# Attention masks and the first conv tap from GpSimd to VectorE, h scalings between the q evictions, x squares and roots a chunk earlier

**Profile.** The page is one execution under the profiler, slowest core; times in us unless marked ns, Lnnn a source line. Parts: engine busy times, 40 slices in busy tenths (PEclk is TensorE's granted clock), DMA queues, the critical chain, the costliest instruction groups (busy, mean ns, idle before and its releaser), DMA issues.

```text
span 1767.0 us, 29092 instructions; the slowest of 8 cores (1761.8 to 1767.0 us)
## 1 busy us (share of the span) xinstructions
PE 1695.2 (96%) x8394; PEld 780.3 (44%) x8506; DVE 942.1 (53%) x1256; ACT 796.4 (45%) x1596; POOL 595.6 (34%) x964
## 2 busy tenths in 40 slices
PE   4999999999999999989999999999999999999998
PEld 2444444444444444434444444444444444444443
DVE  1535354453535445353773855738647476474672
ACT  3545454544546454452652534515435254253451
POOL 3323333222323223244341433414324244242341
PEclk9999999999999999999999999999999999999999
DMA  9941020202102020159951012011120120201201
GB/s 168 188 109 44 31 89 25 96 19 67 38 34 85 24 96 22 51 82 178 224 99 70 31 37 84 2 60 60 34 87 1 54 67 25 94 3 48 72 1 49
DMA packets 43323, 116.97 MB, mean 66 GB/s; under 512 B 3488, under 2 KB 3616, under 8 KB 43168
## 3 DMA queue, kind: packets, MB, share of 16 engines
q1 hardware_dynamic: 27552, 84.69, 14.2%
q0 software_dynamic: 15616, 30.41, 11.2%
HBM read 103.55 MB, written 41.94 MB: 82 GB/s over the span
## 4 chain that ended last, share of the span: by engine, by line
PE 83%; issue 5%; ACT 4%; DVE 3%; POOL 2%; DMA 2%; ACTq 0%; POOLq 0%; SPq 0%; DVEq 0%
PE ps L483 34%; PE ps L356 19%; PE ps L412 17%; PE ps L399 4%; ACT s_tmp L603 2%; PE ps L454 2%; PE ps L449 2%; PE ps L348 2%; PE ps L390 1%; DVE s_tmp L732 1%; DVE s_tmp L709 1%; DMA s_hnT<-hT 1%; DMA s_X<-x 1%; PE ps L368 1%; POOL s_rs L804 1%
## 5 line engine op out<-in xcount | busy, mean ns | idle before, releaser
L483 PE MATMUL ps<-s_hnT,s_W 128*128 128x512 bf16 x2816 | 609.7, 379 | 1.6 <-DMA s_hnT<-hT 1.6
L755 DVE SCALAR_TENSOR_TENSOR s_tmp<-ps,s_cst,s_tmp 128x511 f32<-128x511 f32 x704 | 478.5, 743 | 120.4 <-POOL s_tmp L906 102.1
L356 PE MATMUL ps<-s_nT,s_W 128*128 128x512 bf16 x2072 | 481.0, 385 | 26.7 <-DVE s_AC L718 20.5
L483 PEld LDWEIGHTS ps<-s_hnT,s_W 128*128 128x128 bf16 x2816 | 275.3, 98 | 333.1 <-issue 2.0
L633 ACT ACTIVATE s_tmp<-ps,s_cst 128x512 f32<-128x512 f32 x352 | 241.1, 687 | 224.7 <-PE ps L483 219.5
L356 PEld LDWEIGHTS ps<-s_nT,s_W 128*128 128x128 bf16 x2112 | 204.1, 99 | 281.8 <-issue 59.7
L898 POOL TENSOR_TENSOR s_actT<-s_tmp,s_tmp 128x512 bf16<-128x512 f32 x176 | 224.3, 1275 | 134.7 <-ACT s_tmp L620 130.7
L732 DVE TENSOR_TENSOR s_tmp<-ps,s_tmp 128x512 f32<-128x512 f32 x128 | 85.1, 689 | 223.9 <-ACT s_tmp L603 137.7
L860 POOL TENSOR_TENSOR s_mergedT<-s_tmp,s_tmp 128x512 bf16<-128x512 f32 x64 | 81.0, 1265 | 257.3 <-DVE s_tmp L732 253.7
L505 ACT ACTIVATE s_tmp<-s_X 128x1024 bf16<-128x1024 f32 x32 | 33.8, 1057 | 252.5 <-DVE s_X L766 252.5
L796 POOL TENSOR_SCALAR s_va<-s_ss 128x1 f32<-128x1 f32 x96 | 18.4, 192 | 369.8 <-ACT s_tmp L505 256.2
(11 more groups left out here) (75 smaller groups left out, 1470.9 us busy)
## 6 DMA issues: line engine op xcount, KB each, us to landing
s_X<-x SPq DMA_DIRECT2D x32, 512.0 KB, 6.3
h<-s_X SPq DMA_DIRECT2D x32, 512.0 KB, 2.6
s_X<-h SPq DMA_DIRECT2D x32, 512.0 KB, 8.2
out<-s_X SPq DMA_DIRECT2D x32, 512.0 KB, 2.6
s_W<-wst POOLq DMA_DIRECT2D x24, 512.0 KB, 15.3
s_W<-wst POOLq DMA_DIRECT2D x12, 768.0 KB, 32.3
hT<-s_hT SPq DMA_DIRECT2D x32, 256.0 KB, 2.0
s_hnT<-hT SPq DMA_DIRECT2D x8, 1024.0 KB, 5.8
```

What stands on the lines that cost most here:

```text
L356: ins = pe.matmul(bank(key), ap[:, kc * 128:(kc + 1) * 128], nT[:, kc, :], start=kc == 0, stop=kc == 7)
L483: ins = pe.matmul(bank(key), W[:, m, kc * 128:(kc + 1) * 128], hnT[:, :, kc, :], start=kc == 0, stop=kc == 7)
L755: dve.scalar_tensor_tensor(out=a[:, lo:T], in0=bank(("up", t, m))[:, 0:T - lo], scalar=cc(C_FW + m * 3 + kk), in1=a[:, lo:T], op0=ALU.mult ...
```

**Timings so far.**

| | us |
|---|---|
| median of 3 runs | 1769.07 |
| the profiled execution | 1768.53 |
| its span on the slowest core (core 2) | 1767.0 |
| spans of the 8 cores | 1761.8 to 1767.0 |
| TensorE busy in that span | 1695.2 |
| VectorE busy | 942.1 |
| ScalarE busy | 796.4 |
| GpSimd busy | 595.6 |

**Computes.**

```python
xn = rms_norm(h, mix_norm)
proj = xn @ w_in + b_in
q, k, v, cb, cc, cx, ga, gc = split(proj)      # 512,128,128,512,512,512,1024,1024
attn = sliding_window_attention(q, k, v, sinks) # 8 heads of 64, 2 kv heads, window 128, blocks of 128
conv = cb * causal_depthwise_conv(cc * cx, conv_w)      # 3 taps
merged = sigmoid(ga) * (attn @ wa) + sigmoid(gc) * (conv @ wc)
h = h + merged @ w_out
hn = rms_norm(h, ffn_norm)
gate, val = split(causal_depthwise_conv(hn @ w_up, ffn_conv_w))
h = h + (silu(gate) * val) @ w_down
out = rms_norm(h, final_norm)
```

**Modification.**

`maskp` and `maskc` lie side by side in `cbf`, and PT holds the block before in its first 1024 columns and the own block in the second 1024. The two mask operations on two engines become one on VectorE, over both halves (for the very first block over the own half alone). Tap 2 of the conv goes from GpSimd to VectorE, right behind CX. The wait for the halo columns moves behind it. ScalarE's h scalings of row groups 2 and 3 go ahead of the evictions of q2 and q3. x_square goes from chunks 2..5 to 1..4, and GpSimd's root from behind the merges of chunks 3..6 to ahead of those of chunks 2..5. SyncE loads the x rows of tile 1 once `cb` of chunk 2 is full.

```diff
-        maskp = cbf[:, 128:256]
+        masks = cbf[:, 128:384]
         maskc = cbf[:, 256:384]
...

-                pe.wait_ge(mkc_done, gq + 1)
-                if gq > 0:
-                    pe.wait_ge(mkp_done, gq)
+                pe.wait_ge(mk_done, gq + 1)
...
                 for g in range(4):
+                    if t > 0 and g >= 2:
+                        h_scale(t - 1, g)
                     key = ("q", t, g)
...
-                if t > 0:
-                    h_scale(t - 1, 2)
-                    h_scale(t - 1, 3)
                 scores(t, 0)
...
-                    if t < L and 2 <= c <= 5:
-                        x_square(t + 1, c - 2)
+                    if t < L and 1 <= c <= 4:
+                        x_square(t + 1, c - 1)
                     if t < L and 3 <= c <= 6:
                         x_scale(t + 1, c - 3)
...
-            def mask_own(t, qb):
+            def mask(t, qb):
                 gq = 4 * t + qb
                 dve.wait_ge(exp_done, n_exp(t, qb, 1, 1))
-                p3 = PT[gq % 2][:, 1024:2048].rearrange("p (h q) -> p h q", h=8)
-                dve.tensor_tensor(out=p3, in0=p3, in1=maskc.unsqueeze(1).to_broadcast([128, 8, 128]),
-                                  op=ALU.mult).then_inc(mkc_done, 1)
+                if gq == 0:
+                    p = PT[0][:, 1024:2048].rearrange("p (h q) -> p h q", h=8)
+                    m = maskc.unsqueeze(1).to_broadcast([128, 8, 128])
+                else:
+                    p = PT[gq % 2][:].rearrange("p (c h q) -> p c h q", c=2, h=8)
+                    m = masks.rearrange("p (c q) -> p c q", c=2).unsqueeze(2).to_broadcast([128, 2, 8, 128])
+                dve.tensor_tensor(out=p, in0=p, in1=m, op=ALU.mult).then_inc(mk_done, 1)
...
+                    dve.wait_ge(ccx_done, 4 * t + c + 1)
+                    if c >= 2:
+                        dve.wait_ge(convT_done, 4 * t + c - 1)
+                    elif t > 0:
+                        dve.wait_ge(mg_done, 8 * t)
+                    dve.tensor_scalar(out=a[:], in0=cx[:, 2:T + 2], scalar1=cc(C_CW + c * 3 + 2), scalar2=0.0,
+                                      op0=ALU.mult, op1=ALU.add).then_inc(cvt_done, 1)
                     dve.wait_ge(hp_done, 4 * t + c + 1)
-                    dve.wait_ge(cw_done, 4 * t + c + 1)
-                    dve.wait_ge(ccx_done, 4 * t + c + 1)
-                    dve.scalar_tensor_tensor(out=a[:], in0=cx[:, 1:1 + T], scalar=cc(C_CW + c * 3 + 1), in1=a[:],
-                                             op0=ALU.mult, op1=ALU.add).then_inc(cvt_done, 1)
-                    dve.wait_ge(cvt_done, 8 * t + 2 * c + 1)
-                    dve.scalar_tensor_tensor(out=a[:], in0=cx[:, 0:T], scalar=cc(C_CW + c * 3), in1=a[:],
-                                             op0=ALU.mult, op1=ALU.add).then_inc(cvt_done, 1)
+                    for k in (1, 0):
+                        dve.wait_ge(cvt_done, 12 * t + 3 * c + 2 - k)
+                        dve.scalar_tensor_tensor(out=a[:], in0=cx[:, k:k + T], scalar=cc(C_CW + c * 3 + k), in1=a[:],
+                                                 op0=ALU.mult, op1=ALU.add).then_inc(cvt_done, 1)
...
-            def mask_before(t, qb):
-                ...
-                pool.wait_ge(exp_done, n_exp(t, qb, 0, 1))
-                pool.tensor_tensor(out=p3, in0=p3, in1=maskp.unsqueeze(1).to_broadcast([128, 8, 128]),
-                                   op=ALU.mult).then_inc(mkp_done, 1)
...
                     pool.wait_ge(ccx_done, n + 1)
-                    if c >= 2:
-                        pool.wait_ge(convT_done, n - 1)
-                    elif t > 0:
-                        pool.wait_ge(mg_done, 8 * t)
-                    pool.tensor_scalar(out=tmp[2 + c % 2][:], in0=cx[:, 2:T + 2], scalar1=cc(C_CW + c * 3 + 2), scalar2=0.0,
-                                       op0=ALU.mult, op1=ALU.add).then_inc(cw_done, 1)
                     pool.wait_ge(hp_done, n + 1)
                     pool.tensor_copy(out=cxh[:, c, :], in_=cx[:, T:T + 2]).then_inc(hs_done, 1)
-                    if c < 3:
-                        mask_before(t, c + 1)
...
                 for c in range(8):
+                    if t < L and 2 <= c <= 5:
+                        root("x", t + 1, c - 2)
                     pool.wait_ge(gm_done, 16 * t + 2 * c + 2)
...
-                    if t < L and 3 <= c <= 6:
-                        root("x", t + 1, c - 3)
...
-                    sp.wait_ge(*full(("cb", 0, 3)))
+                    sp.wait_ge(*full(("cb", 0, 2)))
```

More of the change, by code:

```diff
@@ L220, in build_nc @@
         v_done = newsem("v_done")
-        mkc_done = newsem("mkc_done")
+        mk_done = newsem("mk_done")
         ccx_done = newsem("ccx_done")
@@ L234, in build_nc @@
         rs_done = newsem("rs_done")
-        mkp_done = newsem("mkp_done")
         kvh_done = newsem("kvh_done")
         hp_done = newsem("hp_done")
-        cw_done = newsem("cw_done")
         hs_done = newsem("hs_done")
@@ L695, in vector_program @@
                                   in1=cc(C_BV, 128).unsqueeze(1).to_broadcast([128, 4, 128]), op=ALU.add).then_inc(v_done, 1)
-                mask_own(t, 0)
+                mask(t, 0)
                 for c in range(4):
@@ L705, in vector_program @@
                                              in1=tmp[c % 2][:], op0=ALU.add, op1=ALU.mult).then_inc(ccx_done, 1)
-                    dve.wait_ge(hp_done, 4 * t + c + 1)
-                    dve.wait_ge(cw_done, 4 * t + c + 1)
-                    dve.wait_ge(ccx_done, 4 * t + c + 1)
-                    dve.scalar_tensor_tensor(out=a[:], in0=cx[:, 1:1 + T], scalar=cc(C_CW + c * 3 + 1), in1=a[:],
-                                             op0=ALU.mult, op1=ALU.add).then_inc(cvt_done, 1)
-                    dve.wait_ge(cvt_done, 8 * t + 2 * c + 1)
-                    dve.scalar_tensor_tensor(out=a[:], in0=cx[:, 0:T], scalar=cc(C_CW + c * 3), in1=a[:],
-                                             op0=ALU.mult, op1=ALU.add).then_inc(cvt_done, 1)
+                    dve.wait_ge(ccx_done, 4 * t + c + 1)
[5 more added lines that the diff above has]
+                                      op0=ALU.mult, op1=ALU.add).then_inc(cvt_done, 1)
+                    dve.wait_ge(hp_done, 4 * t + c + 1)
+                    for k in (1, 0):
+                        dve.wait_ge(cvt_done, 12 * t + 3 * c + 2 - k)
+                        dve.scalar_tensor_tensor(out=a[:], in0=cx[:, k:k + T], scalar=cc(C_CW + c * 3 + k), in1=a[:],
+                                                 op0=ALU.mult, op1=ALU.add).then_inc(cvt_done, 1)
                     dve.wait_ge(*full(("cb", t, c)))
-                    dve.wait_ge(cvt_done, 8 * t + 2 * c + 2)
+                    dve.wait_ge(cvt_done, 12 * t + 3 * c + 3)
                     if t > 0:
@@ L720, in vector_program @@
                     if c < 3:
-                        mask_own(t, c + 1)
+                        mask(t, c + 1)
                     dve.wait_ge(*full(("pv", t, c)))
@@ L805, in root @@
                                    op=ALU.pow).then_inc(rs_done, 1)
-            def mask_before(t, qb):
-                gq = 4 * t + qb
-                if gq == 0:
-                    return
-                pool.wait_ge(exp_done, n_exp(t, qb, 0, 1))
-                p3 = PT[gq % 2][:, 0:1024].rearrange("p (h q) -> p h q", h=8)
-                pool.tensor_tensor(out=p3, in0=p3, in1=maskp.unsqueeze(1).to_broadcast([128, 8, 128]),
-                                   op=ALU.mult).then_inc(mkp_done, 1)
             pool.memset(mhalf[:], -0.5).then_inc(set_done, 1)
@@ L828, in gpsimd_program @@
             pool.wait_ge(cst_in, 16)
-            pool.wait_ge(cbf_in, 16)
             for t in range(ntiles):
-                mask_before(t, 0)
                 if t == L:
@@ L838, in gpsimd_program @@
                     if n >= 2:
-                        pool.wait_ge(cvt_done, 2 * (n - 2) + 2)
+                        pool.wait_ge(cvt_done, 3 * (n - 1))
                         pool.wait_ge(hs_done, n)
```

**After the run.** The kernel now needs 2.3% less time.

The changed kernel takes 1729.63 us (median of 4 runs, 1726.69 to 1730.32) against 1769.55 (4 runs). The ratio is 0.9772, 95% interval 0.9755 to 0.9789: 40 us faster. The profiled execution took 1730.32 us around a span of 1728.7; 38.2 us less than the one before. The forecast was 1730.0 with the range 1727 to 1739.

The account below looks back on a forecast made before the run. TensorE, busy 1695.2 of 1767.0 us, was taken as the bound. Removing 20.5 + 2.0 + 9.3 + 7.2 = 39.0 us of waits and low clock from 1768.53 gives 1729.5, as a median 1730.0; range 1727 to 1739.

Parts of the forecast that it names:

- Contention as the cause of the late chunk: Conv chunk 0: VectorE and GpSimd slow each other, a 0.68 us mask taking 1.73; seven TensorE waits, 20.5 us.
- The mask at 1.2 us: Attention stage: the joined mask of 2048 elements a row on VectorE takes 1.2 us, bounds 0.68 and 3.4.
- B: Rival, chance 0.09: the new mask pattern loses its rate, 2.5 us at most; about 7 us over seven tiles, 1737 us.
- C: Rival, chance 0.03: VectorE bounds the conv stage with a 3.4 us mask, 1775 us; decides from about 3.25 us.
- The first tap at 0.70: Conv chunk: the first tap, moved to VectorE, takes 0.70 us, bounds 0.3 and 2.58; a small gain.
- h scalings: ScalarE before the exponentials: moving two h scalings ends the exponentials 0.75 us earlier, not 2.18, because scores are late next.
- The margin of 0.45 us: Tile 3, chunk 0: VectorE's product ends about 0.45 us before TensorE needs it, so the wait goes.
- Mask, tap and scalings together: Chunk 0 of tiles 1 to 7: together they remove waits worth 20.5 us and L390's late start, 2.0 us.
- Rival A: Chance 0.13: part of the cover is missing, convT 0.3 to 0.6 us late, L390 still late; 4 us, 1734 us.
- Clock, 9.3 us: Mixer: low TensorE clock follows the waits; four low stretches cost 6.4 us, the last tile 2.9, together 9.3.
- Merge waits, 7.2 us: Output projection: seven waits for GpSimd's last merge go, with x squares earlier and roots ahead of the merge: 7.2 us.
- The border stays 1.6 us: Border to the FFN: TensorE's 1.6 us wait for hn rows stays; may go or grow by about 1.5.

Follow-up runs that it names:

- p_mask: The kernel before with only the masks changed, joined into one operation on VectorE: 1743.83 us, ratio 0.9859.
- ghost: The changed kernel with a GpSimd product on a buffer nobody reads added where its masks stood: 1745.84 us, ratio 0.9869 to the kernel before.
- mask2: The changed kernel with every mask applied twice on VectorE: 1739.22 us, ratio 0.9832 to the kernel before.
- no_hs: The changed kernel with the two h scalings back behind the k eviction: 1730.95 us, ratio 0.9783 to the kernel before.
- no_tap: The changed kernel with the first conv tap back on GpSimd: 1729.46 us, ratio 0.9773 to the kernel before.
- p_x: The kernel before with only the x squares, roots and first x loads moved: ratio 0.9970, profiled 1763.60 us.
- hold: The changed kernel with query block 0's mask applied four times in tiles 1 to 7: ratio 0.9957 to the kernel before, profiled 1760.52 us.
- p_hs: The kernel before with only the two h scalings moved between the q evictions: ratio 0.9982, profiled 1766.77 us.
- x_late: The changed kernel with the x loads of tile 1 back at the fourth conv chunk: profiled 1729.18 us, another run 1729.56.
- border2: The changed kernel with up weight loads 15 to 18 held back behind the last tile's last merge: 1725.78 us, ratio 0.9758 to the kernel before.

**Why the prediction was right, and where its steps were off.**

The predicted 1730.0 us met 1729.63. The mechanism is the predicted one, but that the number is met to 0.4 us is in part luck: two misses of 3 to 4 us, one at the border and one in what the waits cost, cancel each other. Step by step:

- **Contention as the cause of the late chunk.** Shown, not only argued: p_mask gives 26 of the 40 us, ghost takes 16 back with nobody waiting for the added product. What it delays, GpSimd's copies of the halo columns, VectorE waited for 0.2 us in all.
- **The mask at 1.2 us.** 1.22 us in the median; rivals B and C fall. C's turning point, 3.25 us a mask, wasn't tried; mask2 shows that at 2.5 us the mixer half loses 12.6 us: B's 7 us for that price was too cheap, and C's charge of every microsecond above 2.0, 32 x 0.5 = 16, too dear.
- **The first tap at 0.70.** Mis-sized: 0.49 us. It is 0.26 us faster than the operations of the same width with a second tensor; the forecast sum doesn't depend on it. The estimate from the figure of the Trainium skill (VectorE: DVE Perf Modes, "The perf-mode tier table") was 0.35; the measurement lies between and decides.
- **h scalings.** The gain of 0.75 us, held by the scores, is 0.68 in no_hs.
- **The margin of 0.45 us.** Mis-sized: 0.07. The prediction put TensorE's need at the end of its running matmul, where in full flow the next one starts 0.16 us sooner, and behind the late start of L390, 0.28 us, which its own sum removes; the two make up 0.44. (Its 6.94 us for a chunk of TensorE span a row with 23 matmuls of 24; undisturbed a chunk takes 337.80 - 330.99 = 6.81.) The wait vanished all the same, but only just.
- **Mask, tap and scalings together.** The text let the three together remove the wait, and the runs bear it out: without the tap 0.3 us a tile come back, without the scalings 0.65. Rival A priced missing cover at 4 us; no_hs makes it 3.7 from tile 0 to tile 7 and 4.3 with tile 7, no_tap 2.0 and 2.3.
- **Clock, 9.3 us.** The low stretches are gone from the mixer. p_x removes short waits and leaves them, hold brings them back by a wait: the step is shown. How many of the waits are followed by one is not explained by their length: at 2.3 us they were one or two a core in ghost and five of six on core 0 in p_hs. What else decides stays open. The prediction let the clock explain all of the 4.9 us between cores 0 and 2; the last tile's low stretch, which core 0 doesn't have, is about 3 of them, the border wait 0.7 (1.6 against 0.9).
- **Merge waits, 7.2 us.** Gone; p_x alone measures 5 us by its ratio (3.4 to 7.1).
- **x loads at nothing.** Right (x_late).
- **The border stays 1.6 us.** This step failed. On core 2 the wait did stay, at 1.4 us, but after the change it was 0.8 to 2.7 us by core (0.8 to 1.8 before), and behind the two longest TensorE ran at 1.2 GHz for a while: core 7 lost 1.1 us by the longer wait and 12.21 - 10.52 = 1.7 by the clock. So cores 0 and 7 set the time, 3.2 and 4.1 us behind core 2. I had kept the hn load's 16.2 us as a given and counted no clock there. border2 shows that it was the weight loads queued ahead of it.
- **What a wait costs.** The error at the border stayed hidden behind another: core 2 itself went from 1767.0 to 1724.6, 42.4 us and 3.4 more than my sum. The sum took the waits from the list, which counts from the end of the last matmul, while in full flow the next one starts 0.16 us before that end (in border2 a group ends at 788.38 + 13.98 = 802.36 and the next starts at 802.20). Over the 14 waits for convT and the merge that is 2.2 us. The late start of L390 cost 0.07 us more a tile than listed (0.35 against 0.28 in tile 3 of core 0), 0.5 in all, and the start of the kernel (0.5) and the border wait (0.2) were shorter on core 2. The idle 0.16 us ahead of 343.00 in the earlier trace rows is no standstill: the row has 23 matmuls of 24, so one record is missing, and core 0, whose trace has all 24, shows no gap there.

**What to carry to other kernels.**

An operation whose longest duration is two or three times its shortest is being held by something: put the other engine's timeline beside it before costing it. Moving work to the busier engine can shorten a chain where the two engines stand in each other's way. To price a supporting edit of 2 or 4 us, take it out of the finished kernel and compare the distance from tile to tile: the median of whole times hid both here, and so did the list of waits, which leaves out the shortest. When a wait is removed, look at what the faster kernel meets next: here one DMA behind others at the border between the halves, worth 4 us and mended by issuing four loads later.

**What the runs showed of the hardware.**

A VectorE operation with two inputs in SBUF made next to no headway while one of GpSimd's products of 2.0 to 2.1 us ran: before, masks and taps ended 0.53 and 0.54 us after GpSimd's operation did (352.72 against 352.18 for the tap), at 0.68 and 0.75 us undisturbed; in ghost the larger mask, 1.22 undisturbed, ended 1.09 us after. VectorE operations with an input in PSUM were not held: the 704 of the FFN half (L758) take 737 to 752 ns each, with 176 GpSimd products of 1.27 us running among them. GpSimd's two-column copies take 0.20 us alone and 0.64 to 1.19 beside VectorE. The Trainium skill (GPSIMD Engine Reference, "Specifications") says that GpSimd shares its SBUF interfaces with VectorE and that they contend where VectorE has two SBUF inputs. By that rule, the trace agrees; what I had not expected is that the loss is the whole overlap.

A 1 MB load landed in 17.1 us with four weight loads of 1 MB of fp32 each issued in the 12 us before it, and in 6.1 us without them, the engines' mean share in the ten microseconds around its issue (780 to 790 us) being 1.06 and 0.71.
